# FFN up-projection of a streaming encoder layer: weight blocks taken in pairs instead of one at a time

## What was changed

The loop over 22 single chunks becomes a loop over 11 groups of two. A group issues both weight loads, then the 8 gate matmuls of its first chunk, the 8 gate matmuls of its second, the 8 value matmuls of the first and the 8 value matmuls of the second. Its epilogue follows in pairs as well: both copies, both GpSimd multiplies, the four VectorE multiply-adds alternating between the chunks, both Gelus, both multiplies into `hb`. The number of instructions, their shapes and all buffers (three `wst`, two `apre`, two `gab`, four `cacc`, eight banks) stay as they are.

```diff
@@ -1024,38 +1024,54 @@
         layer_norm(r1, "r1", 0, 1, x1f, "r1")
         P.add("act", lambda e: e.activation(x1b[:, :, 0:N], x1f[:, :, 0:N], AF.Copy), reads=["r1"], writes=["mixed"])
 
-        for c in range(NFC):
-            i, wv_ = wload(None, 2048, "p (k c) -> p k c", k=8)
-            P.dma("sp", wv_, wup_s[:, c * 256:(c + 1) * 256].rearrange("(kc p) c -> p kc c", p=128),
-                  reads=WUP_RES, writes=[f"wst{i}"])
-            ai = rot("apre", 2)
-            ap_ = apre[ai]
-            apv = ap_[:, 0:nseq * (L + 2)].rearrange("p (s l) -> p s l", s=nseq)
-
-            def up_consume(cc, ps, psr, c=c, ai=ai, apv=apv):
-                if cc == 0:
-                    P.add("pool", lambda e: e.tensor_copy(apv[:, :, 0:2], ahv[:, c, :, :]),
-                          reads=["ahalo"], writes=[f"apre{ai}"])
-                    P.add("act", lambda e: e.activation(apv[:, :, 2:2 + L], v3(ps), AF.Copy),
-                          reads=[psr], writes=[f"apre{ai}"])
-                    P.add("pool", lambda e: e.tensor_copy(ahv[:, c, :, :], apv[:, :, L:L + 2]),
-                          reads=[f"apre{ai}"], writes=["ahalo"])
-                    k = rot("cacc", NCACC)
+        def ffn_group(cl):
+            loads = []
+            for c in cl:
+                i, wv_ = wload(None, 2048, "p (k c) -> p k c", k=8)
+                P.dma("sp", wv_, wup_s[:, c * 256:(c + 1) * 256].rearrange("(kc p) c -> p kc c", p=128),
+                      reads=WUP_RES, writes=[f"wst{i}"])
+                loads.append((c, i, wv_))
+            ab, vb_ = [], []
+            for half, lst in ((0, ab), (1, vb_)):
+                for (c, i, wv_) in loads:
+                    bk, bkr = bank()
+                    for kc in range(8):
+                        P.add("pe", lambda e, bk=bk, kc=kc, wv_=wv_, half=half: e.matmul(
+                            bk[:, 0:N], wv_[:, kc, half * 128:(half + 1) * 128], x1b[:, kc, 0:N],
+                            start=(kc == 0), stop=(kc == 7)), reads=["mixed", f"wst{i}"], writes=[bkr])
+                    lst.append((bk, bkr))
+            ais = [rot("apre", 2) for _ in loads]
+            ks = [rot("cacc", NCACC) for _ in loads]
+            apvs = [apre[ai][:, 0:nseq * (L + 2)].rearrange("p (s l) -> p s l", s=nseq) for ai in ais]
+            for (c, i, wv_), ai, apv in zip(loads, ais, apvs):
+                P.add("pool", lambda e, c=c, apv=apv: e.tensor_copy(apv[:, :, 0:2], ahv[:, c, :, :]),
+                      reads=["ahalo"], writes=[f"apre{ai}"])
+            for (c, i, wv_), ai, apv, (bk, bkr) in zip(loads, ais, apvs, ab):
+                P.add("act", lambda e, apv=apv, bk=bk: e.activation(apv[:, :, 2:2 + L], v3(bk[:, 0:N]), AF.Copy),
+                      reads=[bkr], writes=[f"apre{ai}"])
+            for (c, i, wv_), ai, apv in zip(loads, ais, apvs):
+                P.add("pool", lambda e, c=c, apv=apv: e.tensor_copy(ahv[:, c, :, :], apv[:, :, L:L + 2]),
+                      reads=[f"apre{ai}"], writes=["ahalo"])
+            for (c, i, wv_), ai, apv, k in zip(loads, ais, apvs, ks):
+                a3 = v3(cacc[k][:, 0:N])
+                P.add("pool", lambda e, c=c, apv=apv, a3=a3: e.tensor_tensor(
+                    a3, apv[:, :, 0:L], cwf[:, c, 0:1].unsqueeze(1).to_broadcast([128, nseq, L]), ALU.mult),
+                    reads=[f"apre{ai}", "prm"], writes=[f"cacc{k}"])
+            for j in range(1, 3):
+                for (c, i, wv_), ai, apv, k in zip(loads, ais, apvs, ks):
                     a3 = v3(cacc[k][:, 0:N])
-                    P.add("pool", lambda e: e.tensor_tensor(
-                        a3, apv[:, :, 0:L], cwf[:, c, 0:1].unsqueeze(1).to_broadcast([128, nseq, L]), ALU.mult),
-                          reads=[f"apre{ai}", "prm"], writes=[f"cacc{k}"])
-                    for j in range(1, 3):
-                        P.add("dve", lambda e, j=j: e.scalar_tensor_tensor(
-                            a3, apv[:, :, j:j + L], cwf[:, c, j:j + 1], a3, ALU.mult, ALU.add),
-                            reads=[f"apre{ai}", "prm", f"cacc{k}"], writes=[f"cacc{k}"])
-                    P.add("act", lambda e: e.activation(gab[ai][:, 0:N], cacc[k][:, 0:N], AF.Gelu),
-                          reads=[f"cacc{k}"], writes=[f"gab{ai}"])
-                else:
-                    P.add("dve", lambda e: e.tensor_tensor(hb[:, c, 0:N], ps, gab[ai][:, 0:N], ALU.mult),
-                          reads=[psr, f"gab{ai}"], writes=["hb"])
-
-            proj(x1b, "mixed", wv_, f"wst{i}", 2, N, up_consume)
+                    P.add("dve", lambda e, j=j, c=c, apv=apv, a3=a3: e.scalar_tensor_tensor(
+                        a3, apv[:, :, j:j + L], cwf[:, c, j:j + 1], a3, ALU.mult, ALU.add),
+                        reads=[f"apre{ai}", "prm", f"cacc{k}"], writes=[f"cacc{k}"])
+            for (c, i, wv_), ai, k in zip(loads, ais, ks):
+                P.add("act", lambda e, ai=ai, k=k: e.activation(gab[ai][:, 0:N], cacc[k][:, 0:N], AF.Gelu),
+                      reads=[f"cacc{k}"], writes=[f"gab{ai}"])
+            for (c, i, wv_), ai, (bk, bkr) in zip(loads, ais, vb_):
+                P.add("dve", lambda e, c=c, ai=ai, bk=bk: e.tensor_tensor(hb[:, c, 0:N], bk[:, 0:N], gab[ai][:, 0:N], ALU.mult),
+                      reads=[bkr, f"gab{ai}"], writes=["hb"])
+
+        for c0 in range(0, NFC, 2):
+            ffn_group(list(range(c0, min(c0 + 2, NFC))))
 
         for cg in range(4):
             bk0, bkr0 = bank()
```

## The program it belongs to

```python
D_MODEL, D_FF, FFN_CONV = 1024, 2816, 3
...
def causal_dwconv(x, w, hist):
    K = w.shape[0]
    T = x.shape[1]
    xp = jnp.concatenate([hist.astype(x.dtype), x], axis=1)
    y = xp[:, :T] * w[0]
    for j in range(1, K):
        y = y + xp[:, j:j + T] * w[j]
    return y, xp[:, xp.shape[1] - (K - 1):]
...
    mixed = jax.nn.sigmoid(gA) * y_gdn + jax.nn.sigmoid(gB) * y_sc
    x = layer_norm(ALPHA * x + mixed @ w_o, ln1_g, ln1_b)

    a, vff = jnp.split(x @ w_up, [D_FF], axis=-1)
    a, ffn_new = causal_dwconv(a, ffn_conv_w, ffn_hist)
    x = layer_norm(ALPHA * x + (jax.nn.gelu(a, approximate=False) * vff) @ w_down, ln2_g, ln2_b)
```

## The kernel as it stood

| | before |
|---|---|
| time, median of 3 runs | 15169.21 us (15167.41 to 15194.21) |
| time of the profiled execution | 15214.36 us |
| span of its slowest core (core 7) | 15212.7 us |
| granted TensorE clock, cores 0 to 3 / 4 to 7 | 0.656 / 0.642 |
| TensorE matmuls busy | 8724.7 us (57%) |
| VectorE busy | 7683.0 us (51%) |
| ScalarE busy | 4328.6 us (28%) |
| GpSimd busy | 3565.5 us (23%) |
| chain of waits, by engine | PE 32%, DVE 22%, issue 14%, DMA 11%, ACT 10%, POOL 9% |
| VectorE, `cacc` multiply-adds of the up-projection (L1049) | 792 instructions, 374.5 us |

### Its profile

The page is one execution under the profiler, slowest core; times in us unless marked ns, Lnnn a source line. Parts: engine busy times, 40 slices in busy tenths (PEclk is TensorE's granted clock), DMA queues, the critical chain, the costliest instruction groups (busy, mean ns, idle before and its releaser), DMA issues.

```text
span 15212.7 us, 259828 instructions; the slowest of 8 cores (15115.4 to 15212.7 us)
## 1 busy us (share of the span) xinstructions
PE 8724.7 (57%) x86627; PEld 6903.7 (45%) x86627; DVE 7683.0 (51%) x13826; ACT 4328.6 (28%) x9226; POOL 3565.5 (23%) x5266
## 2 busy tenths in 40 slices
PE   3555555555555656565656666665566666655553
PEld 2444444444444445454544444444444444444443
DVE  3655555555555556565544444444444444444443
ACT  2333333333333333333322222222222222222221
POOL 1122121221212121212222222222222222222221
PEclk7555565555555555555667666676776666677775
DMA  2111111112111111111233332333333323333324
GB/s 84 52 59 49 59 51 59 57 44 66 48 55 47 54 35 37 34 37 34 69 87 96 88 94 85 90 102 107 91 95 87 94 85 90 104 107 94 95 79 115
DMA packets 1865023, 1107.73 MB, mean 73 GB/s; under 512 B 78783, under 2 KB 1818709, under 8 KB 1858602
## 3 DMA queue, kind: packets, MB, share of 16 engines
q1 hardware_dynamic: 1863722, 1091.11, 24.6%
HBM read 1032.71 MB, written 58.27 MB: 72 GB/s over the span
## 4 chain that ended last, share of the span: by engine, by line
PE 32%; DVE 22%; issue 14%; DMA 11%; ACT 10%; POOL 9%; DVEq 1%; ACTq 0%; SPq 0%; POOLq 0%
PE bank L460 9%; DVE cacc L548 5%; DMA wst<-win_s 5%; PE bank L822 4%; PE bank L800 4%; DVE Sp L889 3%; PE bank L811 3%; ACT preqkv L537 2%; ACT post L552 2%; DVE cacc L1049 2%; DVE vb L760 2%; PE bank L1072 2%; DMA wst<-wdn_s 2%; DVE kbg L747 1%; POOL sqb L564 1%
## 5 line engine op out<-in xcount | busy, mean ns | idle before, releaser
L460 PE MATMUL bank<-xT,wst 128*128 128x256 bf16 (+1 forms) x16384 | 2505.8, 326 | 787.4 <-DMA wst<-win_s 405.6
L460 PEld LDWEIGHTS bank<-xT,wst 128*128 128x128 bf16 x16384 | 1831.6, 117 | 1413.1 <-issue 930.0
L548 DVE SCALAR_TENSOR_TENSOR cacc<-preqkv,prm,cacc 128x256 f32<-128x256 bf16 (+1 forms) x3552 | 1745.6, 561 | 1134.1 <-POOL cacc L542 1133.0
L542 POOL TENSOR_TENSOR cacc<-preqkv,prm 128x256 f32<-128x256 bf16 (+1 forms) x1184 | 785.0, 693 | 4242.2 <-ACT preqkv L537 4242.2
L460 PE MATMUL bank<-mixed,wst 128*128 128x256 bf16 (+1 forms) x7488 | 964.2, 291 | 612.1 <-ACT mixed L1025 295.4
L570 PE MATMUL bank<-sqb,ones_bf 128*128 128x256 bf16 (+1 forms) x664 | 230.5, 352 | 1727.7 <-POOL sqb L564 1722.4
L460 PEld LDWEIGHTS bank<-mixed,wst 128*128 128x128 bf16 x7488 | 740.7, 106 | 835.5 <-issue 705.7
L889 DVE SCALAR_TENSOR_TENSOR Sp<-Sp,eGl,bank 128x128 f32<-128x128 f32 x2080 | 721.6, 347 | 431.4 <-PE bank L884 218.8
L570 PEld LDWEIGHTS bank<-sqb,ones_bf 128*128 128x128 bf16 x664 | 69.2, 104 | 1894.3 <-issue 1892.1
L804 ACT ACTIVATE Ym<-bank 64x512 bf16<-64x512 f32 (+1 forms) x1292 | 655.0, 584 | 790.8 <-PE bank L800 790.5
L552 ACT ACTIVATE post<-cacc 128x256 bf16<-128x256 f32 (+1 forms) x1184 | 452.1, 411 | 1338.5 <-DVE cacc L548 1335.7
(11 more groups left out here) (187 smaller groups left out, 16364.9 us busy)
## 6 DMA issues: line engine op xcount, KB each, us to landing
wst<-win_s SPq DMA_DIRECT2D x1024, 512.0 KB, 4.8
wst<-wup_s SPq DMA_DIRECT2D x396, 512.0 KB, 4.8
wst<-wdn_s SPq DMA_DIRECT2D x144, 512.0 KB, 4.1
xa<-xp SPq DMA_DIRECT2D x64, 1024.0 KB, 5.1
wst<-wo_s SPq DMA_DIRECT2D x72, 512.0 KB, 4.0
wst<-wdn_s SPq DMA_DIRECT2D x72, 384.0 KB, 4.6
yp<-xa SPq DMA_DIRECT2D x16, 1024.0 KB, 4.0
r<-w_in SPq DMA_DIRECT2D x12, 1024.0 KB, 7.0
```

The source lines that it names most:

```text
L460: P.add("pe", lambda e, bk=bk, kc=kc, cc=cc: e.matmul(bk[:, 0:N], wview[:, kc, cc * 128:(cc + 1) * 128], xin[:, kc, 0:N], start=(kc == 0), ...
L542: P.add("pool", lambda e, ch=ch, a3=a3: e.tensor_tensor(a3, pv[:, ch, :, 0:L], cwg[:, ch, 0:1].unsqueeze(1).to_broadcast([128, nseq, L]), ...
L548: P.add("dve", lambda e, j=j, ch=ch, a3=a3: e.scalar_tensor_tensor(a3, pv[:, ch, :, j:j + L], cwg[:, ch, j:j + 1], a3, ALU.mult, ALU.add), ...
```

## Expected

Prefetch, with a pair holding two of three weight buffers, was to bound the up-projection: plus 160 us for full tiles, some 15 for the sample tile, about 25 back from the down-projection; sum plus 150, 15320 us, between 15200 and 15470.

## Timing with the edit

The kernel now needs 0.86% more time.

| | before | after |
|---|---|---|
| time, median of 10 runs | 15170.58 us (15164.2 to 15226.63) | 15314.67 us (15290.35 to 15335.23) |
| ratio to before | | 1.0086 (1.0075 to 1.0097) |
| slowest core of the profiled execution | 15212.7 us | 15322.5 us |
| mean span of the 8 cores | 15164.1 us | 15279.2 us |
| up-projection of a full tile (mean of 17 tiles, 8 cores) | 69.4 us | 76.2 us |

The kernel became slower. The medians lie 144 us apart (0.95%); the ratio, 1.0086, is that of the means, and the one long run before (15226.63 us) pulls it down a little. The up-projection is counted from the end of the ScalarE cast that makes its input to the last multiply into `hb`, the down-projection from there to its last matmul; both are read from the start times in the trace, in every tile of every core.

The account below looks back on a forecast made before the run.

Parts of the forecast that it names:

- The turn: Up-projection, per pair: one load, 8 gate and 8 value matmuls, about 0.3 us signalling; 7.1 us against 5.9.
- 79 us: Up-projection of a full tile after the change, instead of 69.4 us: plus 9.5 per full tile, 160 us for 17.
- The load: Weight load within each up-projection pair, put at 4.8 us.
- The matmuls: The 8 gate and 8 value matmuls within each up-projection pair, put at 1.92 us.
- the lower clock: TensorE's clock may fall in the up-projection, adding up to 1.5 us per pair; carries the top of the range.
- The way to the other side: Up-projection: loads under 4 us, turn 6 us, stage near 67 us, kernel 15110 us; faster by over 0.2% had chance 0.06.
- The estimate of 4.7 us for a pair: Paired up-projection epilogue: some 4.7 us for two chunks against 5.9, as ScalarE no longer waits out a chunk's chain.
- at first: Up-projection before the change: weight loads bound its start, the epilogue only once the banks are full.
- The sample tile: Up-projection of the sample tile: adds some 15 us in the same way as the full tiles.
- The down-projection: Starts on a TensorE that idled less; its first 32 matmuls may give back 1 to 2 us a tile, about 25 us.

## Afterwards

### Why the prediction was right, and where it was not

**The main cause.** The change made the kernel slower because its matmul order (gate halves of both chunks, then value halves of both) keeps two of the three weight buffers in use for a whole pair. The load for the next pair's second chunk is issued only when the first chunk's value half is done, and TensorE then stands still, for 2.4 us in the mean of all pairs after the first. In one full tile the ten waits come to 25.5 us, where TensorE's waits for weights were 6.3 us before. Three runs show it. With the matmuls put back chunk after chunk and the paired epilogue kept, the kernel took 14936.0 us, 0.9862 of before (0.9844 to 0.988), and the up-projection of a full tile 57.1 us, against 76.2 us with the change and 69.4 us before. With a fourth weight buffer added to the change it took 14869.52 us, 0.9815 (0.979 to 0.984), and the stage 52.1 us. With the paired matmuls and the old epilogue it took 15250.07 us, 1.0065 (1.0044 to 1.0086), and the stage 74.4 us: most of the loss without the paired epilogue. The change joined a gain to a larger loss.

**The turn.** The prediction said that a pair would take one load, 16 matmuls and some signalling, 7.1 us (its three terms add up to 7.0), against 5.9 us for two chunks before. The chain of waits after the change is that turn, in that order. Its mean is 6.74 us, the stage 76.2 us where 79 us were forecast, and 6.8 us are added per full tile where 9.5 were forecast.

**Two sizes in the turn were off, in opposite directions.** The load was put at 4.8 us, the median before; after, the median is 4.2 us, and the ten loads on the chain of one tile took 3.6 to 4.7 us, 4.0 us in the mean. On the slowest core the stage moved 167 GB/s before and 146 GB/s after; that the thinner traffic made the loads shorter is likely but not shown. The load was put 0.8 us too high, 8 us in ten turns. The matmuls were put at 1.92 us, the full clock; they took 2.47 us in the mean, which is 5.5 us too little. The prediction named the lower clock, at up to 1.5 us a pair, but kept it out of the sum, as a carrier of the range's top; 0.55 us a pair is what it came to. It belonged in the likeliest case: with 16 filler matmuls in the wait the turns whose 16 matmuls take over 2.5 us all but vanish (36% to 1%), the stage falls to 71.7 us and the kernel to 15192.23 us, 1.0031 of before (1.001 to 1.0051). So 4.5 of the 6.8 us per tile come from the clock and go with it. The Trainium skill ("TensorE: Matmul & The Clock Gate", section "HAM oscillation — how this bites in real kernels") describes this pattern, a burst of 16 matmuls and then a wait for a DMA, with the clock falling every time. Here the bursts are of 32 matmuls, and the trace shows a low clock behind the wait in 36% of the turns, not in all.

**The way to the other side.** The prediction's strongest rival was that lone loads land in under 4 us, a turn takes 6 us, the stage ends near 67 us and the kernel becomes faster. Its load time nearly came true: 4.0 us in the mean on the chain of one tile, and the turns at the full clock took 5.8 to 6.5 us. It failed by the low clock, and by more than that: with the slow matmuls all but gone by the filler a turn still took 6.27 us, the stage 71.7 us, and the kernel stayed above before.

**The epilogue.** The estimate of 4.7 us for a pair stood too high. With a fourth buffer a pair takes 4.13 us in the median and 4.2 us in the mean. It made no difference to the time, since the turn was longer either way.

**A step that failed.** The prediction said that before, the weights bound the stage "at first", because its chain of waits alternates loads and matmuls for 30 us. In a full tile they didn't. The kernel before with a fourth weight buffer took 15149.79 us, 1.0002 (0.9993 to 1.0012), and the stage of a full tile 69.5 us. (In the sample tile they partly did: 49.3 us fell to 45.5 us.) The ScalarE rows of before show why, in just those 30 us:

```profile
11217.84 0.37 ACT L1039 ACTIVATE apre<-bank 128x256 f32<-128x256 f32 x1
11220.42 0.42 ACT L1052 ACTIVATE gab<-cacc 128x256 bf16<-128x256 f32 x1 [2.21 <-DVE cacc L1049]
11220.74 0.37 ACT L1039 ACTIVATE apre<-bank 128x256 f32<-128x256 f32 x1
11223.38 0.42 ACT L1052 ACTIVATE gab<-cacc 128x256 bf16<-128x256 f32 x1 [2.27 <-DVE cacc L1049]
11223.70 0.37 ACT L1039 ACTIVATE apre<-bank 128x256 f32<-128x256 f32 x1
```

A copy came every 2.96 us from the second chunk on, each right behind a Gelu and none with a wait for TensorE: the epilogue's pace was already the limit, and 22 x 2.96 us are 65 of the 69.4 us. In all 17 full tiles of all eight cores only the first copy waited for TensorE. At each step the chain follows one releaser only: at 11241.43 it passes from a copy back to TensorE and its loads, though that copy has no idle time before it. The sum of the prediction was not touched, because it took the length of the stage as measured.

**The small terms.** The sample tile lost 9 us, not 15. The down-projection gave back 0.35 us per tile, not 1 to 2. It does start sooner after TensorE's last matmul (a wait for `hb` of 3.0 us where it was 10.9 us), but its first 32 matmuls still took 5.2 us in the mean of all tiles, against 5.8 us before and 3.84 us at the full clock. Over all, 15320 us were forecast and 15314.67 us measured. The nearness is partly luck. Within a tile, 8 us too much for the loads and 5.5 us too little for the clock mostly cancelled. What remained did not come out so near: the forecast's parts add up to plus 150 us, the same parts as measured, with the little that the rest of the span changed, to plus 115 us on the mean core (110 us on the slowest core of the two profiled executions), while the medians lie 144 us apart. The profiled execution before was one of its slower ones (15214.36 us against a median of 15170.58 us), which can hide some of the growth; these runs don't settle the rest.

### What to carry to other kernels

When work is regrouped to overlap better, count again for how long each rotating buffer is held: a group that holds n - 1 of n buffers to its end has turned a prefetch into a wait, and the gain of the grouping can stay hidden behind it. Here the gain was there (ratio 0.9815 with one more buffer, 0.9862 with the old matmul order), and the matmul order and the epilogue could be paired apart from each other. When a change opens repeated waits on TensorE's path, price the matmuls behind them at what they cost after a wait, not at the full clock; and before calling a stage bound by loads, look whether the engine that takes TensorE's results ever waits for them.

### What the runs showed of the hardware

Sixteen matmuls that nobody reads, placed in a wait of 2.4 us in the mean, made the kernel faster than the change (1.0031 against 1.0086), by keeping the granted clock up: 0.92 over the stage against 0.85 with the change (mean of all cores and full tiles). Not every core got the full clock: on core 4, in one tile with the filler, the granted clock stood at 0.81 and 16 matmuls took 2.27 us, where core 0 ran them in 1.91 us. With the change, whose waits lie between bursts of 32 matmuls, over a third of the waits were followed by 16 matmuls at a low clock (0.55 in the mean); those waits were 2.5 us long in the mean, the others 2.3 us. Before, the granted clock of the stage was 0.885 in the same mean, and it cost nothing, since TensorE was not on the path.

The time of a 512 KB load from issue to landing was longer where the stage was shorter and so moved more per microsecond, though not in strict order: median 3.8 us with the paired matmuls and the old epilogue (stage 74.4 us), 4.2 us with the change (76.2 us) and with the filler (71.7 us), 4.8 us before (69.4 us), 4.9 us with the old matmul order and the paired epilogue (57.1 us), and 5.4 us for the loads into `wst` with the fourth buffer, 4.8 us for those into the fourth (52.1 us). The Trainium skill ("DMA: Bandwidth & Descriptors", section "Latency and other measured facts") says that a lighter load on the memory makes a transfer's fixed cost smaller. The rough trend agrees; these runs don't separate the fixed cost from the sharing of the DMA engines.
